# Moving two matrix products later, one transposition earlier and one root behind two saves in the RWKV pass of a fused decoder layer

## What was changed

In each pass two of the gate products that stood ahead of `zt(last, 0)` go between the two halves of the products behind it, and the other two leave that place; all later gate groups count two lower until `gates(64, 76)`, which does 12 products where `gates(66, 76)` did 10. `ada_rows` goes between the two `zt`. At the end of the pass all gates are done ahead of the transposition of `Sout`, which now goes to bank 7, and both stand ahead of the sum of `C2`; the transposition of `Sb` stays last and goes to bank 6. On ScalarE `root` stands behind `save(10)` and `save(11)`. No work is added or taken away.

```diff
--- before.py
+++ after.py
@@ -1357,13 +1357,14 @@
                         gates(k, k + 3)
                         yy(l + 1, s)
                         xt_turned(l, s)
-                gates(48, 52)
                 zt(last, 0)
-                zt(last, 1)
                 pe.wait_ge(sem("cs_ready"), 2)
                 ada_rows(8 + j, 7)
+                zt(last, 1)
                 pe.wait_ge(sem("tk_ev"), 6 * (j + 1))
                 for s in range(2):
+                    if s:
+                        gates(48, 50)
                     pe.wait_ge(sem("zt_ev"), level_at(j, last, s))
                     if s == 0:
                         take(0, 1)
@@ -1385,7 +1386,7 @@
                         mm(pb[4 + par_][hp, col64(c // 2)], Kt_[sd, pos(c), :], vb(c, 0)[sd, :], c < 2, False)
                 pe.wait_ge(sem("wy_ev"), 2 * (j + 1))
                 take(0, 1)
-                gates(52, 54)
+                gates(50, 52)
                 for s in range(2):
                     for c, par_, i, hp, sd in both(s):
                         m = mm(pb[par_][hp, col64(c // 2)], YT[sd, pos(c), :], vb(c, 1)[sd, :])
@@ -1447,7 +1448,7 @@
                     elif c == 5:
                         ada_cols(8 + j, 7)
                     elif c < 9:
-                        gates(48 + c, 49 + c if c < 8 else 58)
+                        gates(46 + c, 47 + c if c < 8 else 56)
                     else:
                         if c == 9:
                             pe.wait_ge(sem("y_part"), j + 1)
@@ -1480,12 +1481,12 @@
                 y_carried(15).then_inc(sem("ry_done"), 1)
                 give("ry_ev", 2, 3)
 
-                gates(58, 60)
+                gates(56, 58)
                 pe.wait_ge(sem("dec_made"), 4 * j + 1)
                 take(5)
                 heads(lambda hp: mm(pb[5][hp, 0:64], dLT[hp, :], dX[hp, :])).then_inc(sem("dec_done"), 1)
                 give("dec_copied", 5)
-                gates(60, 62)
+                gates(58, 60)
                 pe.wait_ge(sem("dec_made"), 4 * j + 2)
                 take(0)
 
@@ -1498,13 +1499,13 @@
                 take(1)
                 heads(lambda hp: mm(pb[1][hp, 0:64], dYb[hp, :], dXT[hp, :])).then_inc(sem("dec_done"), 1)
                 give("dec_made", 1)
-                gates(62, 64)
+                gates(60, 62)
                 pe.wait_ge(sem("dec_made"), 4 * j + 3)
                 pe.wait_ge(sem("dec_copied"), 3 * j + 3)
                 take(4)
                 heads(lambda hp: mm(pb[4][hp, 0:64], dXT[hp, :], dLTm[hp, :])).then_inc(sem("dec_done"), 1)
                 give("dec_made", 4)
-                gates(64, 66)
+                gates(62, 64)
                 pe.wait_ge(sem("dec_made"), 4 * j + 4)
                 take(5)
 
@@ -1520,14 +1521,20 @@
                     return mm(pb[0][hp, 0:64], dT[hp, 0, :], dLK[hp, 1, 1, :], False, True)
                 heads(dy).then_inc(sem("ry_done"), 1)
                 give("ry_ev", 0)
-                gates(66, 76)
+                gates(64, 76)
                 pe.wait_ge(sem("ry_ev"), 2 * (j + 1))
                 take(0, 1, 2)
                 for g in range(G):
                     m = mm(pb[g][:, 0:GW], hones[:], Y[:, 2 + j, gcol(g)])
                 m.then_inc(sem("sum_done"), 1)
                 give("sum_ev", 0, 1, 2)
-                gates(76, 84)
+                gates(76, 96)
+                pe.wait_ge(sem("dds_ev"), j + 1)
+                take(7)
+                for n in range(NS):
+                    m = heads(lambda hp: mm(pb[7][hp, 64 * n:64 * n + 64], Sout[hp, n, :], idS[hp, :]))
+                m.then_inc(sem("so_done"), 1)
+                give("rw_rows", 7)
                 pe.wait_ge(sem("ysq_ready"), j + 1)
                 take(3, 4, 5)
                 for g in range(G):
@@ -1539,16 +1546,9 @@
                     m = mm(pb[g][:, 0:GW], Lw[64:128, P * j:P * (j + 1)], Lx[64:128, gcol(g)])
                 m.then_inc(sem("sum_done"), 1)
                 give("sum_ev", 0, 1, 2)
-                gates(84, 96)
-                pe.wait_ge(sem("dds_ev"), j + 1)
                 take(6)
-                for n in range(NS):
-                    m = heads(lambda hp: mm(pb[6][hp, 64 * n:64 * n + 64], Sout[hp, n, :], idS[hp, :]))
-                m.then_inc(sem("so_done"), 1)
+                heads(lambda hp: mm(pb[6][hp, 0:64], Sb[hp, 15, :], idS[hp, :])).then_inc(sem("so_done"), 1)
                 give("rw_rows", 6)
-                take(7)
-                heads(lambda hp: mm(pb[7][hp, 0:64], Sb[hp, 15, :], idS[hp, :])).then_inc(sem("so_done"), 1)
-                give("rw_rows", 7)
             def shift_rows(*parts):
 
                 pe.wait_ge(sem("sho_ready"), RT)
@@ -2051,13 +2051,13 @@
                 act.wait_ge(sem("centred"), j + 1)
                 nc.scalar.activation(C2, C1, ACT.Square).then_inc(sem("ysq_ready"), 1)
                 save(9)
-                root(Kc, 5 + 2 * j)
                 save(10)
                 save(11)
+                root(Kc, 5 + 2 * j)
                 act.wait_ge(sem("rw_done"), j + 1)
                 act.wait_ge(sem("so_done"), 2 * (j + 1))
-                copy(SO[:, 0:8, :].rearrange("p a b -> p (a b)"), pb[6][:, :]).then_inc(sem("rw_rows"), 1)
-                copy(SO[:, 8, :], pb[7][:, 0:64]).then_inc(sem("rw_rows"), 1)
+                copy(SO[:, 0:8, :].rearrange("p a b -> p (a b)"), pb[7][:, :]).then_inc(sem("rw_rows"), 1)
+                copy(SO[:, 8, :], pb[6][:, 0:64]).then_inc(sem("rw_rows"), 1)
             for b in range(4):
                 act.wait_ge(sem("sh_turned"), b + 1)
                 n = 512 if b < 3 else P
```

## The program it belongs to

```python
z = h @ p['w_in']
u_a, p_b, q_c, f_c, i_c, og_c, gate_logits = jnp.split(z, IN_SPLITS, axis=-1)
...
def step(s, inp):                      # RWKV-7, one token, state s[head, value, key]
    r_t, w_t, k_t, v_t, a_t, b_t = inp
    sa = jnp.einsum('nhvk,nhk->nhv', s, a_t)
    s = (s * w_t[:, :, None, :] + sa[..., None] * b_t[:, :, None, :]
         + v_t[..., None] * k_t[:, :, None, :])
    return s, jnp.einsum('nhvk,nhk->nhv', s, r_t)
s_last, y = lax.scan(step, s_prev.astype(F32), seq)
mean = jnp.mean(y, axis=-1, keepdims=True)
var = jnp.mean(jnp.square(y - mean), axis=-1, keepdims=True)
y = ((y - mean) * lax.rsqrt(var + RW_GN_EPS)).reshape(n, l, RW_WIDTH) * ln_w + ln_b
bonus = jnp.sum(r * k * r_k, axis=-1, keepdims=True) * v
y = (y + bonus.reshape(n, l, RW_WIDTH)) * g
...
gates = jax.nn.sigmoid(gate_logits).reshape(n, l, N_BRANCH, D_MODEL)
merged = (gates[:, :, 0] * (y_a @ p['w_lift_a'])
          + gates[:, :, 1] * (y_b @ p['w_lift_b'])
          + gates[:, :, 2] * (y_c @ p['w_lift_c']))
```

## Baseline

| | |
|---|---|
| time, median of 3 | 2230.17 us |
| profiled execution: time, span | 2230.17 us, 2228.4 us |
| PE busy | 2159.3 us (97%), 18887 instructions |
| PEld busy | 1608.6 us (72%) |
| DVE busy | 1155.2 us (52%) |
| ACT busy | 393.6 us (18%) |
| chain that ended last | PE 94%, DVE 2%, issue 1% |
| granted TensorE clock | 0.99 of full speed |

### Its profile

How to read it: one execution, slowest core, us unless ns; L and a number is a source line. 1 busy time by engine, 2 the same in 40 slices (tenths; PEclk the granted TensorE clock), 3 DMA queues, 4 the chain that set the end, 5 groups by cost and what they waited for, 6 DMA issues and landing times.

```text
span 2228.4 us, 42606 instructions
## 1 busy us (share of the span) xinstructions
PE 2159.3 (97%) x18887; PEld 1608.6 (72%) x18887; DVE 1155.2 (52%) x1781; ACT 393.6 (18%) x760; POOL 162.1 (7%) x276
## 2 busy tenths in 40 slices
PE   6999999998999999999899998999999999999998
PEld 4666666666666666666666787888888888888887
DVE  5876343353353353353334666666663366667654
ACT  3122121231132132132110003111100011111001
POOL 2620000001002002002000000000000000000000
PEclk8999999999999999999999999999999999999999
DMA  9310242201201111111155221111123211111202
GB/s 316 99 43 12 65 136 80 86 16 47 75 25 57 50 48 57 47 55 47 60 182 183 80 97 57 40 40 40 44 87 103 96 40 39 40 40 61 102 29 79
DMA packets 117541, 161.57 MB, mean 73 GB/s; under 512 B 15890, under 2 KB 87047, under 8 KB 117344
## 3 DMA queue, kind: packets, MB, share of 16 engines
q1 hardware_dynamic: 101568, 132.68, 18.5%
q10 hardware_dynamic: 10992, 15.21, 1.9%
q0 software_dynamic: 4800, 10.97, 1.5%
HBM read 126.24 MB, written 32.59 MB: 71 GB/s over the span
## 4 chain that ended last, share of the span: by engine, by line
PE 94%; DVE 2%; issue 1%; SPq 1%; DMA 1%; ACT 0%; DVEq 0%
PE ps L821 93%; PE ps L825 1%; DVE arena L2200 1%; SPq L515 1%; DVE hT L2200 0%; SPq L532 0%; DVE Y L2203 0%; DMA arena<-in_state_s_dram 0%; DMA hT<-gates 0%; DVE Y L2200 0%; DMA gates<-arena 0%; ACT arena L1797 0%; DVE arena L2400 0%; ACT hT L2104 0%; DVE Y L2787 0%
## 5 line engine op out<-in xcount | busy, mean ns | idle before, releaser
L821 PE MATMUL ps<-hT,W 128*128 128x352 f32 (+1 forms) x3472 | 1002.2, 441 | 13.0 <-issue 5.4
L821 PEld LDWEIGHTS ps<-hT,W 128*128 128x128 f32 x3472 | 650.6, 191 | 281.6 <-issue 29.2
L821 PE MATMUL ps<-arena 64*64 64x64 f32 (+6 forms) x9032 | 404.6, 245 | 24.1 <-issue 20.1
L821 PEld LDWEIGHTS ps<-arena 64*64 64x64 f32 (+2 forms) x9032 | 319.4, 138 | 136.0 <-issue 83.1
L821 PE MATMUL ps<-arena,W 128*128 128x264 f32 x1200 | 278.2, 386 | 1.6 <-DVE arena L2200 1.6
L821 PEld LDWEIGHTS ps<-arena,W 128*128 128x128 f32 x1200 | 227.9, 190 | 41.1 <-issue 2.1
L2200 DVE TENSOR_TENSOR Y<-Y,ps 128x528 f32<-128x528 f32 x150 | 105.7, 705 | 276.5 <-PE ps L821 276.0
L2200 DVE TENSOR_TENSOR arena<-arena 128x1056 f32<-128x1056 f32 (+7 forms) x164 | 146.7, 894 | 58.1 <-PE ps L821 43.7
L1797 ACT ACTIVATE Y<-ps 128x528 f32<-128x528 f32 (+1 forms) x96 | 39.8, 415 | 747.8 <-PE ps L821 396.5
L821 PE MATMUL ps<-Y,W 128*128 128x352 f32 (+1 forms) x592 | 164.3, 434 | 1.9 <-DVE Y L2200 1.3
L821 PEld LDWEIGHTS ps<-Y,W 128*128 128x128 f32 x592 | 112.0, 190 | 49.7 <-DVE Y L2200 1.8
(11 more groups left out here) (312 smaller groups left out, 1478.6 us busy)
## 6 DMA issues: line engine op xcount, KB each, us to landing
W<-in_w_up_dram SPq DMA_DIRECT2D x22, 1024.0 KB, 7.1
W<-in_w_ada_dram SPq DMA_DIRECT2D x8, 2048.0 KB, 10.5
W<-in_w_in_dram SPq DMA_DIRECT2D x13, 1024.0 KB, 7.2
gates<-arena ACTq DMA_DIRECT2D x72, 176.0 KB, 1.9
arena<-xres SPq DMA_DIRECT2D x22, 528.0 KB, 5.0
arena<-gates SPq DMA_DIRECT2D x21, 528.0 KB, 3.7
xres<-arena POOLq DMA_DIRECT2D x16, 528.0 KB, 7.0
W<-in_w_ada_dram SPq DMA_DIRECT2D x32, 256.0 KB, 2.7
```

The costliest lines, as they stand in the source:

```text
L821: return nc.tensor.matmul(out, lhsT, rhs, start=start, stop=stop, skip_group_check=True)
```

## Forecast, written ahead of the run

The prediction took TensorE to bound the four passes, so only its idle time could change. Its terms, -2 + 1.8 + 3.5 = +3.3 us (0.15%), gave about 2233.5 us, range 2227 to 2238.

## Timing with the edit

Run time went up by 0.53%.

The change made the kernel slower: 2244.05 us (median of 4 runs, 2238.93 to 2245.7) against 2230.96 us (4 runs, 2228.4 to 2232.58), ratio 1.0053 with a 95% interval of 1.0031 to 1.0075, so 7 to 17 us.

The account below looks back on a forecast made before the run.

Parts of the forecast that it names:

- a gain of 2 us in the middle of the passes: Runs of 64x64 products mid-pass: two inserted gate products fill part of TensorE's idle, 0.5 us a pass, a guess.
- a loss of 1.8 us at three pass ends: Pass end: transposing Sout waits for bank 7, freed by the last save; about 0.6 us idle with signals, over three passes.
- one of 3.5 us at the fourth end and the lift: After the fourth pass, the lift's third product starts about 3.5 us later than before.
- the late start: Later sum of C2 moves Kc from 1125.96 to near 1135; lift's second product starts at 1143.5 instead of about 1140.5.
- A path of that step: Lift: stores of SO start near 1145, not 1137.43, moving VectorE's first lift operation from 1146.29 to about 1150.

## Review

### Why the prediction was wrong

The forecast was +3.3 us, no change within 0.2%, from a gain of 2 us in the middle of the passes, a loss of 1.8 us at three pass ends and one of 3.5 us at the fourth end and the lift. The change made the kernel 0.53% slower (interval 0.31% to 0.75%), about 12 us, outside the range. Of the 8.5 us between the two, about 4 are the middle (2 us gained by the forecast, 2 lost by the runs) and 2.7 the end with the lift (5.3 forecast, 8.0 measured); 1.8 appear in neither part alone. The intervals of the runs reach 2.4 us or more to either side, so these are only the likeliest values.

**The main cause is the end of the passes.** With that part alone the kernel was 0.36% slower (interval 0.22% to 0.49%), 8.0 us of 2231.24. The traces place 7.3 us of it: 0.86 us at each of four pass ends and 3.87 us at the start of the lift. The division rests on the traces; the times alone don't separate the two places, as with the new end in the first three passes only the kernel was 0.21% slower (interval 0.06% to 0.35%).

**The lift: the late start was right, its price a quarter too small (2.9 us forecast, 3.9 measured).** The forecast said that the sum of `C2`, moved behind twelve gate products and a transposition, would make the last operation on `Y` late, that the next passes would hide this and the lift would not. It held: with the new end in the first three passes only, the lift ran as before (15.06 us to the shift rows against 15.07), and with it in the fourth pass too it took 18.94. `Kc`, the operation of VectorE behind that sum, was forecast to start 9 us later and started 13.6 us later, since the passes as a whole ran later (the lift began 5.3 us later than before); against the lift's first product, at 1141.58 us, the last operation on `Y` ended as late as forecast, and TensorE waited 2.7 us for it (3.0 forecast). What was missing is the clock: after this wait the granted clock was 0.67 over 4 us and 0.90 over the next 4, and 36 matmul records took 12.58 us instead of 10.92. That is 1.7 us more. 2.7 + 1.7, less 0.5 us that TensorE had waited here before, gives 3.9. The forecast's 3.5 us held 0.6 us for the fourth pass end and so 2.9 for the lift, with nothing for slower products.

**A path of that step was wrong:** the stores of `SO` were to delay VectorE's first lift operation and through it the third product, and the forecast took its 3.5 us from there. The operation did wait for the stores, and moved from 10.0 to 12.1 us behind the lift's first product, but it ended before the third product needed its bank: TensorE ran its 36 records without a gap. That the wait for `Y` alone would have cost nearly as much in the forecast (3.0 less the 0.5 of before) is why this error is small.

**The pass ends: 0.86 us each, not 0.6.** The wait for the last save before `Sout` could take bank 7 was 0.65 us, as forecast. With only the banks exchanged a pass end grew by 0.72 us, with only the order changed by 0.15 us. The second was left out: the transpositions of `Sout` and `Sb`, one run of small products before, are now two runs with large products between, and take 1.08 and 0.27 us in place of 1.20. Over four ends this is 3.4 us, where 2.4 were forecast.

**The middle: the guess of a 2 us gain failed.** Two gate products among the small products were to fill idle time. The forecast did not look at what the four gate products had covered where they stood: VectorE's copy of `XT`. The trace after has a new wait of 1.0 us a pass for it, 3.9 us in all. Its idle time without a recorded wait is 14.9 us, before it was 20.1; but with the end alone changed, and no gate product moved in the middle, it was 15.5, so that the moved products filled any of it is not shown. With the middle alone changed the kernel was 0.09% slower (interval -0.02% to 0.20%), so a gain of 2 us lies outside the interval and the likeliest value is a loss of 2 us.

**What stays open.** Why the middle doesn't gain isn't settled. With two gate products left ahead of the copy its wait was gone, and the kernel was still 0.17% slower (interval 0.01% to 0.33%). And the two parts alone sum to 0.45%, while the whole change measured 0.53%; the intervals overlap, so no third cause is needed, but none is excluded either.

### What to carry to other kernels

Before work of a saturated engine is moved later, follow the chain that starts from it over the other engines to the first place where the saturated engine needs its end; the passes of a loop may hide it, and the last pass, where other work follows, may not. Before filler is taken from a place, name the operation of another engine that it was covering. Price a wait of TensorE of a few microseconds with the slower products behind it, and where identical stretches differ by several microseconds from trace to trace, settle a change in them by repeated runs and don't credit it with less idle time in one trace.

### What the runs showed of the hardware

In the fourth pass of the kernel before, a long run of small 64x64 products stalls at even spacing. The chain that ended last there:

```profile
1076.01 1.67 issue
1077.67 3.62 PE ps L821 x128
1081.29 1.87 issue
1083.16 2.09 PE ps L821 x126
1085.26 2.02 issue
1087.28 3.70 PE ps L821 x121
```

Three idles of 1.7 to 2.0 us have 128 and 126 products between them, each a weight load and a matmul, so about 256 instructions. The page of the profile lists, for the queue of instructions:

```profile
q8 instruction: 150, 2.46, 0.5%
```

That is 16.4 KB for each of 150 transfers. The Trainium skill (Runtime: NRT & Kernel Launch, Instruction fetch mechanics) describes a refill in blocks of 16 KiB, 256 instructions, fetched while the block before runs, and calls it hidden by the rate of issue. Size and spacing agree with the trace. That these idles are the fetch is an inference from the spacing, and no run took the fetch away; if they are, it is not hidden for these dense products, and there the measurement decides.

The same work also ran at different clocks in different executions. From the products with `sel` (9 columns) to the ones of `arena` with 512 columns the first pass took 17.29 us in the kernel with the end alone changed, 20.29 us in the one with the end changed in three passes, and 20.35 us in the one with the middle alone changed. The windows of the last (us, then PE, PEld, DVE, ACT, POOL with instructions, granted clock of TensorE, DMA share, GB/s):

```profile
557.00:568.00 11.00, 10.99 (x131) 7.14 (x120) 3.83 (x12) 1.54 (x6) 0.00 (x0) 0.69 0.06 19
568.00:579.00 11.00, 10.53 (x114) 6.26 (x112) 6.04 (x18) 0.91 (x3) 0.00 (x0) 1.00 0.01 1
```

The kernel with the end alone changed had 1.00 in its windows from 557 to 573 us. Just before this stretch TensorE had idled twice without a recorded wait: 0.9 and 0.7 us in the kernel with the end alone changed, 1.3 and 1.2 us in the one with the middle alone changed, 1.5 and 1.0 us in the one with the end changed in three passes, and 1.7 and 0.7 us in the kernel before, where the stretch took 18.78 us and the granted clock was 0.62 from 556 to 560 us. In these four traces the stretch was fast where the two idles summed to 1.6 us, and 1.5 to 3.1 us slower where they summed to 2.4 or 2.5. The kernels with the end changed, in all passes or in three, have the same middle, so a part of the spread in the middle is the clock.
